# Sample outputs of the recurrent heads, moved between the contraction tiles of the last two gate products

## The chip, the cores and the metric

One core of a Trainium2 chip runs the kernel. The metric is the device time of one execution in microseconds (us). The engines are TensorE (PE in the profile, PEld its weight loads), VectorE (DVE), ScalarE (ACT), GpSimd (POOL) and SyncE (SP), which issues most transfers.

## The reference

One inference step of a one-layer decoder, for a prompt of 512 tokens and for 8 samples of 4 new tokens each (32 sample tokens, 544 in all), model width 1024. One projection feeds two groups of heads: sparse attention (8 heads) and a gated recurrence (4 heads, state 128x128). Then follow cross attention over 256 memory tokens, a SwiGLU block and a final norm. The part that matters here is the recurrence:

```
def hgrn2_mix(hq, hf, hi, hg, lb, out_g, S0):
    ...
    o, S = hgrn2_scan(q, log_f, k, v, S0)      # o_t = (q_t * decay) S_before + sum over s<=t of A[t, s] v_s
    o = rmsnorm(o, out_g.reshape(HG_HEADS, HG_DV))
    o = o * jax.nn.silu(hg.astype(jnp.float32).reshape(B, T, HG_HEADS, HG_DV))
    return o.reshape(B, T, HG_W).astype(hq.dtype), S
```

For the prompt the state starts at zero; each sample has its own starting state for each head (`state_hgrn`). The normed and gated output, joined to that of the attention, goes through the output projection `w_out`. The new sample states are outputs as well.

## The kernel before

Every engine runs a program of its own, written out by hand; semaphores order them. Activations lie feature by token, so a head's output is 128 features by 544 tokens: columns 0 to 511 the prompt, 512 to 543 the samples, four columns for each.

**PSUM.** Three ring slots of 128x1024 are used in turn by the items that `plan()` lists; TensorE opens an item (`open_item`) only when the item three places earlier has been freed. Beside the ring is HOLD, 128x1024, with a list of users of its own; `open_hold(key)` waits until all users ahead of `key` in that list have been freed. The semaphore `hold_full` counts its fillings and `hold_free` its releases.

**Split products.** A large product in full precision is made of three reduced ones: ScalarE rounds weights to a high part (`weight_hi`, L1700), VectorE or GpSimd computes the rest (`weight_lo`, L630), and TensorE adds high x high, high x low and low x high: per contraction tile six passes of 272 columns, 48 for a product of eight tiles (`split_product`, L729; the passes are L737). `split_product` calls `ready(k)` ahead of each contraction tile. The small products of the recurrence are full fp32, which the trace shows as two passes each.

**The stretch of the change**, in TensorE's order. The values product with level scores between (L1247, L1233). Then four gate products `("hg", m)`, m = 0 to 3. After the second and third come transposes of the keys (L1283), after the third and fourth the state sums of two heads each (L1297). VectorE turns the sums into prompt states (`state_scan`, L2719), which `hg_output` waits for: heads 0 and 1 for the first scan, 2 and 3 for the second. `hg_output(h)` (L1312) has seven prompt products in full fp32 (L1322, L1323), then eight products of 4 columns, each with its own 128x128 starting state as weights (L1325), and one of 32 columns that closes the samples' group (L1327), all in the ring slot of item `("o", h)`. It also waits for the transfer of the starting states (`sload`), which SyncE issues before the gate products. After the outputs, in this order: output 0, output 1, sum 0, output 2, sum 1, output 3, sum 2, tile 0 of the output projection, sum 3, and tiles 1 to 3 (`hg_sum`, L1337: the sum over a head's features of squares, in HOLD; `out_rows`, L1381). Then the normalizing rows (`rows_of_norm`, L1347), the other tiles of the projection as their operands come, and the products for the new sample states (L1356).

**The other queues**, each in its own order:
- ScalarE evacuates each gate product (L2005, L2006), splits a weight, and after the fourth writes four operand tiles (L1994) and finishes the gate's sigmoid. Then `out_squares(h)` (L2021) squares output h into `hK`. Between the squares of head 2 and head 3 it waits for the memory prompt's transfer and squares that (L2032). Then comes the root (L1688, L1689).
- VectorE, after the second scan, computes four operand rests (`mixed_lo`, L2716), the last output gate (`out_gate(3)`, L2697) and signals `gates_ready`; then `out_taken(h)` (L2743) takes each output out of the ring, times the norm's weight and the gate, and frees the slot. Between heads 2 and 3 it scales the memory prompt (L2770). After head 3 it computes the mean (L2773) and refines the root (L2194 to L2197). The later operations with HOLD are L2753 and L2759.
- GpSimd computes weight rests (L630), the samples' value diagonals (L3058), stores the prompt's state (L3086) and scales the starting states in place, `state_scaled(h)` (L3062, L3066), each after output h.
- SyncE issues the weights' transfers, waits for `gates_ready`, issues the memory prompt's (L3249) and then the next weights.

With slots in turn, output 0 takes the slot of the first state sums, output 1 that of the fourth gate product, output 2 that of the second state sums, and output 3 that of output 0.

Of the kernel before, what the change touches and what calls it, by code (L numbers as in the profile page):

```python
# [120 lines left out]
def plan():  # L121
# [194 lines left out]
    for rd in range(2):  # L316
        hold += [("Ss", rd), ("PV", rd)]
    hold += [("As",), ("osum",)] + [("rows", h) for h in range(HH)]
    hold += [("dSs", h) for h in range(HH)] + [("cS",), ("cO",)]
# [15 lines left out]
def build(nc, a, out, cat):  # L335
    ring, hold, chunk_last, chunks, splits, split_free, raws, units = plan()
    ctx = ExitStack()
    with ctx:
# [117 lines left out]
        SQN = take("hg", 2 * 1024)  # L456
        Vbd = SQN.rearrange("p (s n) -> p s n", s=2)
        osmp, orow = hsc[0:NSMP, 0:NSAW], SQN[0:NSMP, 3 * SEQ:4 * SEQ]

# [187 lines left out]
        def freed(key):  # L647
            return psum_free[ring[key] % 3]

        def side_bank(key):  # L650
# [11 lines left out]
        def _(pe):  # L662
# [623 lines left out]
            def state_sums(p):  # L1286
# [12 lines left out]
                last.then_inc(psum_full, 1)  # L1299

            for m in range(HH):
                split_product(("hg", m // 2, m % 2), open_item(("hg", m)), range(KT), OPH, OPL, nothing,
                              True, True).then_inc(psum_full, 1)
                if m == 0:
                    level_scores(7)
                elif m < 3:
                    keys_to_rows(2 * m - 2)
                    keys_to_rows(2 * m - 1)
                if m > 1:
                    state_sums(m - 2)  # L1310

            def hg_output(h):  # L1312

                hs = slice(h * HK, (h + 1) * HK)
                ps = open_item(("o", h))
                pe.wait_ge(sem("scores_done"), 1)
                pe.wait_ge(sem("state_steps"), 8 * (h // 2 + 1))
                pe.wait_ge(sload[h], 16)
                for c in range(QT):
                    cs = slice(c * P, (c + 1) * P)  # L1320
                    if c:
                        mm(ps[:, cs], Sst[:, h, c - 1, :], hQ[:, h, cs], start=True, stop=False)  # L1322
                    mm(ps[:, cs], hi[:, c, hs], AP_[:, h, cs], start=(c == 0), stop=True)  # L1323
                for b in range(DB):
                    mm(ps[:, 512 + DS * b:512 + DS * b + DS], S0[:, h, b * HK:(b + 1) * HK],  # L1325
                       hQ[:, h, SEQ + DS * b:SEQ + DS * b + DS], start=(b == 0), stop=False, skip_group_check=True)
                mm(ps[:, 512:TOK], hi[0:NSMP, QT, hs], AS_[0:NSMP, h, :], start=False, stop=True,  # L1327
                   skip_group_check=True).then_inc(psum_full, 1)

            def hg_sum(h):  # L1330

                if h == 0:
                    open_hold(("osum",))
                    pe.wait_ge(sem("values_in"), 2)
                pe.wait_ge(sem("o_squares"), h + 1)
# [331 lines left out]
        def _(act):  # L1667
# [353 lines left out]
            def out_squares(h):  # L2021

                key = ("o", h)
                full(act, key)
                fn(hK[:, h, :], slot(key)[:, 0:TOK], ACT.Square).then_inc(sem("o_squares"), 1)

            for h in range(HH):
                out_squares(h)
# [143 lines left out]
        def _(dve):  # L2172
# [570 lines left out]
            def out_taken(h):  # L2743

                key = ("o", h)
                dve.wait_ge(sem("o_squares"), h + 1)
                stt(MX[:, 4 + h, :], slot(key)[:, 0:TOK], GV[:, V_HG + h:V_HG + h + 1], hG[:, h, :], ALU.mult,
                    ALU.mult).then_inc(freed(key), 1)

            def out_scaled(h):  # L2750
# [4 lines left out]
            def state_new(h):  # L2755
# [5 lines left out]
                dve.sem_inc(sem("state_new"), 1)  # L2761

            for h in range(3):
                out_taken(h)
# [198 lines left out]
        def _(pool):  # L2963
# [98 lines left out]
            def state_scaled(h):  # L3062

                full(pool, ("o", h))
                x = S0[:, h, :].rearrange("p (b e) -> p b e", b=DB)
# [244 lines left out]
```

## Time and profile before

| what | value |
|---|---|
| median of 3 runs | 1195.51 us |
| the runs | 1194.91, 1195.51, 1202.86 us |
| the profiled execution's time | 1201.74 us |
| its span in the profile | 1199.9 us |
| mean granted TensorE clock over the span | 0.987 |
| TensorE busy | 1149.8 us, 8995 matmul instructions |
| VectorE, ScalarE, GpSimd busy | 569.5, 446.3, 350.4 us |

The span runs from the first to the last instruction of one profiled execution; moments in the rows are counted from its start. A granted clock of 1.00 is 2.4 GHz and 0.50 is 1.2 GHz. In rows that list instructions, a part in brackets says how long the engine was idle before and what ended the wait. Matmuls are pipelined, and the duration of a single one holds part of its neighbours'; the distance between starts, or the chain's pieces, tell what each costs.

### The profile page before, as it was taken

How to read it: one execution, taken by the hardware profiler on the slowest of the kernel's cores; microseconds unless marked ns; L12 is line 12 of the kernel's file. 1: busy time of each engine (PE TensorE's matmuls, PEld its weight loads, DVE VectorE, ACT ScalarE, POOL GpSimd, SP SyncE). 2: the span in 40 equal slices, each digit the busy share in tenths (PEclk: the TensorE clock that was granted, in tenths of full speed). 3: DMA queues.
4: the chain of work that ended last, by engine and by line, in shares of the span. 5: the costliest groups of instructions: out<-in, count | busy, mean ns of one | idle time of the engine just before them, and what ended most of it. 6: DMA issues, size and time to landing. Idle time of an engine off the chain costs nothing.

```text
span 1199.9 us, 20695 instructions
## 1 busy us (share of the span) xinstructions
PE 1149.8 (96%) x8995; PEld 1028.4 (86%) x8995; DVE 569.5 (47%) x781; ACT 446.3 (37%) x747; POOL 350.4 (29%) x222
## 2 busy tenths in 40 slices
PE   5999999999899999999899998999999999999997
PEld 3997564456699999779899887999999999999997
DVE  4522353777436564466630442864444444412332
ACT  6423455676452125221442333243333333311111
POOL 0242100210233163144023200434334433434441
PEclk9999999999999999889999999999999999999999
DMA  5343330420714151214672335232323232323221
GB/s 182 127 144 98 97 106 1 140 72 27 256 41 150 62 175 45 70 54 133 222 280 86 125 153 214 71 106 71 106 71 105 72 102 75 101 68 97 89 70 75
DMA packets 91393, 130.13 MB, mean 108 GB/s; under 512 B 6676, under 2 KB 78728, under 8 KB 89000
## 3 DMA queue, kind: packets, MB, share of 16 engines
q1 hardware_dynamic: 83448, 101.71, 26.0%
q0 software_dynamic: 7856, 27.11, 6.8%
q8 instruction: 71, 1.16, 0.4%
q14 instruction: 18, 0.15, 0.0%
HBM read 120.38 MB, written 12.59 MB: 111 GB/s over the span
## 4 chain that ended last, share of the span: by engine, by line
PE 87%; DVE 6%; ACT 4%; issue 1%; DMA 1%; SPq 0%; DVEq 0%; ACTq 0%
PE ring L737 47%; PE hold L839 6%; PE ring L711 5%; PE ring L1233 2%; PE ring L1148 2%; PE ring L1247 2%; PE ring L934 2%; PE ring L945 2%; PE ring L1432 1%; PE hold L965 1%; PE ring L784 1%; PE ring L1381 1%; PE ring L1495 1%; PE ring L721 1%; DVE weight_lo L630 1%
## 5 line engine op out<-in xcount | busy, mean ns | idle before, releaser
L630 POOL TENSOR_TENSOR weight_lo<-w_ring,weight_hi 128x1024 fp32r<-128x1024 f32 (+1 forms) x108 | 263.3, 2439 | 559.7 <-ACT weight_hi L1700 559.7
L1700 ACT ACTIVATE weight_hi<-w_ring 128x1024 fp32r<-128x1024 f32 (+1 forms) x135 | 140.3, 1040 | 389.1 <-PE ring L737 325.5
L737 PE MATMUL ring<-operand_hi,weight_hi 128*128 128x272 f32 (+1 forms) x1056 | 219.4, 289 | 0.3 <-ACT arena L2006 0.3
L737 PE MATMUL ring<-operand_lo,weight_hi 128*128 128x272 f32 (+1 forms) x1056 | 218.9, 288 | 0.0
L737 PE MATMUL ring<-operand_hi,weight_lo 128*128 128x272 f32 (+1 forms) x1056 | 217.7, 287 | 0.0
L737 PEld LDWEIGHTS ring<-operand_hi,weight_hi 128*128 128x128 f32 (+1 forms) x1056 | 164.6, 187 | 3.9 <-issue 2.8
L737 PEld LDWEIGHTS ring<-operand_lo,weight_hi 128*128 128x128 f32 (+1 forms) x1056 | 164.6, 187 | 0.4
L737 PEld LDWEIGHTS ring<-operand_hi,weight_lo 128*128 128x128 f32 (+1 forms) x1056 | 164.6, 186 | 0.4
L1680 ACT ACTIVATE arena<-ring 128x1024 f32<-128x1024 f32 (+9 forms) x85 | 61.2, 727 | 97.2 <-PE ring L737 55.3
L839 PE MATMUL hold<-arena,w_ring 128*128 128x504 f32 (+1 forms) x192 | 77.1, 520 | 1.2 <-DVE arena L2356 1.2
L2809 DVE TENSOR_TENSOR x_res<-x_res,ring 128x544 f32<-128x544 f32 x24 | 17.3, 720 | 119.9 <-PE ring L737 119.6
L737 PE MATMUL ring<-hidden_hi,weight_lo 128*128 128x272 f32 x352 | 72.9, 288 | 0.0
L737 PE MATMUL ring<-hidden_hi,weight_hi 128*128 128x272 f32 x352 | 72.8, 288 | 0.0
L737 PE MATMUL ring<-hidden_lo,weight_hi 128*128 128x272 f32 x352 | 72.6, 288 | 0.0
L2945 DVE TENSOR_TENSOR hidden_lo<-arena,hidden_hi 128x544 fp32r<-128x544 f32 x22 | 55.2, 2508 | 20.8 <-ACT hidden_hi L2160 20.8
L737 PEld LDWEIGHTS ring<-hidden_hi,weight_hi 128*128 128x128 f32 x352 | 55.4, 188 | 0.0
L737 PEld LDWEIGHTS ring<-hidden_lo,weight_hi 128*128 128x128 f32 x352 | 55.3, 188 | 0.0
L630 DVE TENSOR_TENSOR weight_lo<-w_ring,weight_hi 128x1024 fp32r<-128x1024 f32 (+1 forms) x27 | 32.2, 1193 | 48.5 <-ACT weight_hi L1700 47.7
L737 PEld LDWEIGHTS ring<-hidden_hi,weight_lo 128*128 128x128 f32 x352 | 55.0, 189 | 0.0
L2933 DVE TENSOR_TENSOR arena<-arena 128x544 f32<-128x544 f32 x22 | 24.1, 1094 | 50.8 <-ACT arena L1675 50.8
L1864 ACT ACTIVATE arena<-ring,small 128x128 f32<-128x128 f32 (+3 forms) x64 | 33.7, 527 | 32.2 <-PE ring L945 20.8
L1432 PE MATMUL ring<-weight_hi,mem_hi 128*128 128x256 f32 x128 | 36.9, 288 | 5.0 <-DVE weight_lo L630 5.0
(441 smaller groups left out, 2202.1 us busy)
## 6 DMA issues: line engine op xcount, KB each, us to landing
w_ring<-in_w_in SPq DMA_DIRECT2D x13, 1024.0 KB, 5.5
w_ring<-in_ffn_w_gate SPq DMA_DIRECT2D x11, 1024.0 KB
w_ring<-in_ffn_w_up SPq DMA_DIRECT2D x11, 1024.0 KB, 5.3
w_ring<-in_ffn_w_down SPq DMA_DIRECT2D x8, 1024.0 KB, 5.2
arena<-in_cache_mem_k SPq DMA_DIRECT2D x6, 1024.0 KB, 7.2
arena<-in_cache_mem_v SPq DMA_DIRECT2D x5, 1024.0 KB, 12.1
w_ring<-in_ca_wk SPq DMA_DIRECT2D x4, 1024.0 KB, 5.2
w_ring<-in_ca_wv SPq DMA_DIRECT2D x4, 1024.0 KB, 6.5
```

The costliest lines, as they stand in the source:

```text
L630: self.ops.tensor_tensor(half_of(WL, self.x, kk, cols), w, half_of(WH, self.x, kk, cols).bitcast(F32), ALU.subtract).then_inc(sem("weights ...
L711: last = mm(ps[0][:, tt * 256:(tt + 1) * 256], rows[px][:, m * KH + k, tt * P:(tt + 1) * P], w[pw][:, k, :], start=(m == 0 and k == 0 and ...
L737: last = mm(ps[0:cols, hf * 512:hf * 512 + HALF], half_of((WH, WL)[pw], x, KT, cols)[:, i, :], (xh, xl)[px][:, k, hf * HALF:(hf + 1) * HAL ...
L839: last = mm(o, w[:, k, :], v[:, m, :, e, half:half + nb], start=(k == 0), stop=(k == 15))
L934: last = mm(ps[:, g * 512:g * 512 + (i + 1) * P], qrT[rows, r, i * P:(i + 1) * P], kT[rows, s, 0:(i + 1) * P], start=True, stop=True)
L945: last = tr(ps[:, at:at + P], Pb[:, n % 2, g * 512 + k * P:g * 512 + (k + 1) * P], ident)
L1432: last = mm(ps[:, m * 256:(m + 1) * 256], (MNH, MNL)[px][:, hf * KH + k, m * P:(m + 1) * P], half_of((WH, WL)[pw], x, KH, 256)[:, k, :], s ...
L1680: fn(out_, in_, COPY).then_inc(freed(key), 1)
L1700: fn(half_of(WH, y, kk, cols), w, COPY).then_inc(sem("weights_hi"), 1)
L1864: ins = fn(Pb[:, n % 2, g * 512:g * 512 + L], ps[:, g * 512:g * 512 + L], EXP, bias=snm[:, x:x + 1], accum_out=DEN[:, i, at:at + 1])
L2933: step(tt_(t, t, fsig[:, m, :], ALU.mult))
L2945: tt_(HIDL[:, j, :], htmp, HIDH[:, j, :].bitcast(F32), ALU.subtract).then_inc(sem("hidden"), 1)
```

## The change

The sample part leaves `hg_output`. A generator `sample_outputs` computes it for all four heads in columns 272 to 399 of HOLD, as a user `("so",)` of its own between `("As",)` and `("osum",)`. It stops after every second sample of a head; with the head's closing product these are four portions for each head, 16 in all. `split_product` of the third and the fourth gate product gets `between` as its `ready`, which runs one portion ahead of each contraction tile: heads 0 and 1 in the third product, 2 and 3 in the fourth.

ScalarE copies the 128x128 result to SBUF (`osam`) ahead of its first square, and squares all heads' sample columns at once after output 0 has come; its four squares and VectorE's four takings then have 512 columns. VectorE has two new products of 128x128 (`samples_taken`) ahead of the first taking. `hg_output` no longer waits for the states' transfers, and the wait for the values moves along. `state_scaled(h)` on GpSimd waits for the samples' result as a whole, not for output h. No transfer is added or taken away.

```
-    hold += [("As",), ("osum",)] + [("rows", h) for h in range(HH)]
+    hold += [("As",), ("so",), ("osum",)] + [("rows", h) for h in range(HH)]
...
+            def sample_outputs():
+
+                open_hold(("so",))
+                for h in range(HH):
+                    pe.wait_ge(sload[h], 16)
+                    o = sample_bank()[:, h]
+                    for b in range(DB):
+                        mm(o[:, DS * b:DS * b + DS], S0[:, h, b * HK:(b + 1) * HK],
+                           hQ[:, h, SEQ + DS * b:SEQ + DS * b + DS], start=(b == 0), stop=False, skip_group_check=True)
+                        if b % 2 and b < DB - 1:
+                            yield
+                    if h == 0:
+                        pe.wait_ge(sem("values_in"), 2)
+                    last = mm(o, hi[0:NSMP, QT, h * HK:(h + 1) * HK], AS_[0:NSMP, h, :], start=False, stop=True,
+                              skip_group_check=True)
+                    if h < HH - 1:
+                        yield
+                last.then_inc(hold_full, 1)
+                yield
+
+            samples = sample_outputs()
+
+            def between(k):
+                next(samples, None)
+
             for m in range(HH):
-                split_product(("hg", m // 2, m % 2), open_item(("hg", m)), range(KT), OPH, OPL, nothing,
-                              True, True).then_inc(psum_full, 1)
+                split_product(("hg", m // 2, m % 2), open_item(("hg", m)), range(KT), OPH, OPL,
+                              between if m > 1 else nothing, True, True).then_inc(psum_full, 1)
...
-                pe.wait_ge(sload[h], 16)
...
-                    mm(ps[:, cs], hi[:, c, hs], AP_[:, h, cs], start=(c == 0), stop=True)
-                for b in range(DB):
-                    mm(ps[:, 512 + DS * b:512 + DS * b + DS], S0[:, h, b * HK:(b + 1) * HK],
-                       hQ[:, h, SEQ + DS * b:SEQ + DS * b + DS], start=(b == 0), stop=False, skip_group_check=True)
-                mm(ps[:, 512:TOK], hi[0:NSMP, QT, hs], AS_[0:NSMP, h, :], start=False, stop=True,
-                   skip_group_check=True).then_inc(psum_full, 1)
+                    last = mm(ps[:, cs], hi[:, c, hs], AP_[:, h, cs], start=(c == 0), stop=True)
+                last.then_inc(psum_full, 1)
...
-                fn(hK[:, h, :], slot(key)[:, 0:TOK], ACT.Square).then_inc(sem("o_squares"), 1)
-
+                if h == 0:
+                    act.wait_ge(hold_free, hold[("so",)] + 1)
+                    step(fn(hK[:, :, SEQ:TOK], osam, ACT.Square))
+                fn(hK[:, h, 0:SEQ], slot(key)[:, 0:SEQ], ACT.Square).then_inc(sem("o_squares"), 1)
+
+            act.wait_ge(hold_full, hold[("so",)] + 1)
+            fn(osam, sample_bank(), COPY).then_inc(hold_free, 1)
...
+            def samples_taken():
+
+                dve.wait_ge(hold_free, hold[("so",)] + 1)
+                o = MX[:, 4:4 + HH, SEQ:TOK]
+                step(tt_(o, osam, hG[:, :, SEQ:TOK], ALU.mult))
+                step(tt_(o, o, bc(GV[:, V_HG:V_HG + HH], 2, NSMP), ALU.mult))
...
+            samples_taken()
             for h in range(3):
                 out_taken(h)
...
-                full(pool, ("o", h))
+                pool.wait_ge(hold_full, hold[("so",)] + 1)
```

## Rows read from the trace of the kernel before

**Rows 1.** The page, part 4: the chain that ended last, by engine.

```profile
PE 87%; DVE 6%; ACT 4%; issue 1%; DMA 1%; SPq 0%; DVEq 0%; ACTq 0%
```

**Rows 2.** Busy time by stage: window, its length, busy us, granted clock, DMA share, GB/s.

```profile
470.00:475.00 5.00, 5.00 (x46) 4.94 (x45) 3.41 (x10) 4.94 (x9) 3.18 (x3) 1.00 0.02 3
480.00:485.00 5.00, 5.00 (x18) 3.50 (x19) 0.78 (x1) 0.62 (x1) 1.90 (x1) 0.50 1.00 301
510.00:515.00 5.00, 5.00 (x18) 3.80 (x17) 2.08 (x3) 0.66 (x1) 0.00 (x0) 0.50 0.00 0
```

**Rows 3.** The chain in order of time: start us, us, engine, line.

```profile
463.45 6.01 PE ring L737 x48
469.46 1.78 PE ring L1297 x16
...
472.81 1.68 PE ring L1325 x16
474.49 0.33 PE ring L1327 x2
...
477.75 3.21 PE ring L1325 x16
...
496.01 5.47 PE ring L1381 x42
...
501.49 1.13 PE hold L1347 x4
```

**Rows 4.** TensorE in order of time, around level scores inside a values product.

```profile
416.11 3.68 PE L1233 MATMUL ring<-arena 128*128 128x64 f32 x32
419.60 0.37 PE L1247 MATMUL ring<-weight_hi,operand_hi 128*128 128x256 f32 x1
419.80 0.28 PE L1247 MATMUL ring<-weight_hi,operand_lo 128*128 128x256 f32 x1
```

**Rows 5.** VectorE in order of time, 425 to 530 us; one row from 476 to 477.

```profile
436.34 2.64 DVE L2647 TENSOR_TENSOR arena<-arena 128x1024 f32<-128x1024 f32 x1 [4.64 <-PE ring L1233]
438.90 3.44 DVE L2648 TENSOR_TENSOR arena<-arena 128x1024 f32<-128x1024 f32 x1
...
475.34 2.41 DVE L2716 TENSOR_TENSOR operand_lo<-arena,operand_hi 128x544 fp32r<-128x544 f32 x1
...
478.31 0.71 DVE L2697 TENSOR_TENSOR arena<-arena 128x544 f32<-128x544 f32 x1
...
482.21 0.78 DVE L2747 SCALAR_TENSOR_TENSOR mix<-ring,vectors,arena 128x544 f32<-128x544 f32 x1 [2.25 <-ACT arena L2025]
...
496.36 0.71 DVE L2773 TENSOR_SCALAR mean_square<-hold 128x544 f32<-128x544 f32 x1
...
500.54 0.73 DVE L2197 TENSOR_TENSOR rstd<-rstd,arena 128x544 f32<-128x544 f32 x1
```

**Rows 6.** GpSimd in order of time, 405 to 560 us.

```profile
434.14 3.75 POOL L3058 TENSOR_TENSOR arena<-arena,cst 32x1024 f32<-32x1024 f32 x2 [0.54 <-ACT arena L1990]
437.86 3.40 POOL L630 TENSOR_TENSOR weight_lo<-w_ring,weight_hi 128x1024 fp32r<-128x1024 f32 x1
...
474.99 2.19 POOL L3066 TENSOR_TENSOR arena<-arena 128x1024 f32<-128x1024 f32 x1
481.60 1.90 POOL L3066 TENSOR_TENSOR arena<-arena 128x1024 f32<-128x1024 f32 x1 [4.42 <-PE ring L1327]
```

**Rows 7.** ScalarE in order of time, 425 to 530 us.

```profile
433.70 0.36 ACT L1990 ACTIVATE arena<-hold 32x256 f32<-32x256 f32 x1
...
475.05 0.60 ACT L2025 ACTIVATE arena<-ring 128x544 f32<-128x544 f32 x1
...
488.75 1.05 ACT L2032 ACTIVATE h_norm<-arena 128x1024 f32<-128x1024 f32 x1
```

**Rows 8.** DMA issues from 478 to 500 us: KB each, median us from issue to landing.

```profile
arena<-in_mem_prompt SPq DMA_DIRECT2D x1, 1024.0 KB, 4.9
```

**Rows 9.** One line's instructions: ns min/median/max, first and last start us, form.

```profile
L2770 DVE TENSOR_SCALAR arena<-arena,small x2: 753/1572/2390, 492.7 to 493.4; 128x1024 f32<-128x1024 f32 x2
```

More of the change, by code:

```diff
@@ L457, in build @@
         Vbd = SQN.rearrange("p (s n) -> p s n", s=2)
+        osam = hsc[:, 0:HH * NSMP].rearrange("p (h t) -> p h t", h=HH)
         osmp, orow = hsc[0:NSMP, 0:NSAW], SQN[0:NSMP, 3 * SEQ:4 * SEQ]
@@ L648, in freed, with sample_bank @@
             return psum_free[ring[key] % 3]
+        def sample_bank():
+            return HOLD[:, HALF:HALF + HH * NSMP].rearrange("p (h t) -> p h t", h=HH)
         def side_bank(key):
@@ L1333, in hg_sum @@
                     open_hold(("osum",))
-                    pe.wait_ge(sem("values_in"), 2)
                 pe.wait_ge(sem("o_squares"), h + 1)
@@ L2746, in out_taken @@
                 dve.wait_ge(sem("o_squares"), h + 1)
-                stt(MX[:, 4 + h, :], slot(key)[:, 0:TOK], GV[:, V_HG + h:V_HG + h + 1], hG[:, h, :], ALU.mult,
+                stt(MX[:, 4 + h, 0:SEQ], slot(key)[:, 0:SEQ], GV[:, V_HG + h:V_HG + h + 1], hG[:, h, 0:SEQ], ALU.mult,
                     ALU.mult).then_inc(freed(key), 1)
+            def samples_taken():
[3 more added lines that the diff above has]
+                step(tt_(o, o, bc(GV[:, V_HG:V_HG + HH], 2, NSMP), ALU.mult))
             def out_scaled(h):
```

## The prediction

> **What bounds the kernel now.** I read the page first, for the shares of the chain that ended last: TensorE carries 87% of it [rows 1]. Microseconds are to be had only where TensorE waits, where it does needless work, or where its clock is low. Next, the busy time by stage over the change's neighbourhood. In the 5 us from 470 and in those from 480 TensorE is busy throughout, but from about 474.8 to 485.5 the granted clock is near half (0.50 in the row shown, against 1.00 before it) [rows 2]. Nothing waits there, and the stretch of 10.7 us does the work of some 5.3. Last, the chain of waits in order of time [rows 3]: the fourth gate product starts at 463.45 and ends at 469.46; then the second pair of state sums (1.78 us), then per head seven prompt matmuls (14 passes; from 471.24 to 472.81 for the first head, 1.57) and the sample part: 1.68 us for eight products of 4 columns in two passes each, and 0.33 for the one that closes them. At the half clock the same 16 passes took 3.21. So the sample outputs are 4 x 2.01 = 8.05 us at full clock, all on the path, and the change moves exactly these.
>
> I call the end of the fourth product E (469.46) and give moments as E plus something. Before, the chain goes from E over the four head outputs to the sums over squares, to the mean on VectorE at 496.36 = E+26.9 [rows 5], whose refined root is ready at 501.27 (the last operation starts at 500.54), and TensorE, meanwhile in 42 passes of the output projection (5.47 us from 496.01), reaches the normalizing rows at 501.49 [rows 3]. Both arrive within 0.2 us: delaying either delays the end.
>
> **Part by part: TensorE.** Nothing is removed: 36 sample matmuls (72 passes) go from after E to before it, in 16 portions, one ahead of each contraction tile of the last two products. The products are dense (6.01 us for 48 passes, 125 ns each), so there is no hole to fill, and E moves by 8.05 us plus the cost of breaking in 16 times. The trace has one like it: where level scores stand inside a values product, the passes before and after run at 0.11 to 0.12 apart, the first after the scores is followed by a gap of 0.20 (419.60 to 419.80), and the entry costs nothing [rows 4]. I take 0.09 x 16 = 1.4. The bounds: below, each portion's four loads of weights hide under the product's passes, which would take off as much as 4 x 1.68 = 6.7 us (but the 32 passes of level scores in the same rows, 3.49 us to the next product pass or 0.109 each, hid none of theirs, so I stay near the upper end); above, twice the gap, 3. The new E' is E+9.5. The waits that it adds to TensorE (state loads, values, the freed scores region) were all met by 434 or earlier, the last of them when the values leave on ScalarE at 433.70 [rows 7].
>
> **ScalarE.** New: a copy and a square, both of 128x128 (256 columns out of the same tensor took 0.36, so 0.3 for each), and four squares shorter by 32 columns (nothing: 0.03 each). The first square stood at 475.05 = E+5.6 because the fourth product's evacuation, a weight split, four operand copies and a sigmoid precede it [rows 7]. Now it ends at E'+5.6+0.6+0.6 = E'+6.8 (its own 0.60). TensorE, without sample work, has sums and two head outputs behind it at E'+1.78+2x1.57 = E'+4.9. It waits 1.9 us in the first sum over squares. Before, the sample work covered this.
>
> **GpSimd and VectorE: where I see the loss.** Scaling of the sample state, four operations of 1.9 us on GpSimd, waited for one head output each: they started at 474.99, 481.60 and two later ones [rows 6]. Now all four wait for one event met at E', and stand in a row behind the state steps. What such a row does to VectorE is in the trace. Two VectorE products of one shape, all operands in SBUF, took 2.64 from 436.34 and 3.44 from 438.90; each ended 1.1 us after the GpSimd operation that it met (437.89, 441.26), and that second GpSimd operation itself, begun at 437.86, took 3.40, the first product's end included [rows 5, 6]. They take turns, whole instructions each. Operations with one operand in PSUM aren't touched: 0.78 at 482.21, inside GpSimd's 481.60 to 483.50. The Trainium skill says the same (SBUF — State Buffer, Who interferes with whom): the port pair that VectorE shares with GpSimd is an exclusive lock, held for a whole instruction, and it counts a VectorE instruction with two SBUF inputs among those that need it. The rule speaks against this change. Without it the sum below would be some 3.7 us less; the trace agrees [rows 5, 6].
>
> The turns, from E': GpSimd's weight split and the store go as before; its first scaling runs from +5.5 to +7.7 and holds the third operand rest (2.41 from 475.34 before as well, where the gate of its size took 0.71 alone [rows 5]), ending +8.3; second scaling to +10.1, fourth rest to +10.7; third scaling to +12.5, the last output gate to +13.05 (before E+9.55, 478.31 plus 0.71); fourth scaling to +14.9, then the two new small products (0.2 each), then head 0 is taken (0.78): E'+16.1. Two things hang on this. **Head 3's output** reuses head 0's ring slot, so TensorE, which comes there at E'+10.6, waits until +16.1. **The load of the memory prompt** is queued on SyncE behind the last gate; it needs 4.9 us from issue to landing [rows 8]. Now it is issued at E'+13.15, 3.6 later than from E, and lands about +18.1. ScalarE, in its order, must square that memory (two squares of 1.05 with a readout each, 2.3 us in all) before head 3's square. Before, it was in long before ScalarE came: the first of the two starts at 488.75 with no idle time ahead [rows 7]. Now: squares done E'+20.5, root, head 3's square E'+22.2, last sum over squares done E'+23.4 or, at half clock, +24.3.
>
> VectorE after the memory's squares: small operations 1.6 us, scaling of the memory 2 x 0.75 (one took 2.39 before, held up by GpSimd's last scaling, which is now over: 1.6 gained [rows 9]), head 3 taken, the mean at E'+24.4. Against E+26.9 that is 2.5 less, with E' 9.5 more: **+7.0 us** on VectorE's side. The half clock at 474.8 to 485.5, which the change does take away or makes harmless, is within this: nobody there would have used the time.
>
> TensorE's side: idle from +10.6 to +16.1, after which I expect half clock, as the second such stretch, 0.50 in the row from 510 to 515, came where TensorE waits between the normalizing rows [rows 2]. Its 42 passes take 5.47 at full and about 10 at half clock; begun at +24.3 and recovering half way they end near +32, where the root is there at +29.4. I take 2 of between 0 and 4. The forecast is +9 on the profiled execution: 1201.74 (span 1199.9 and 1.84 around it) to 1210.7.
>
> **From the profiled execution to the median.** The profiled one is 6.2 above the median 1195.51, and the three runs are 1194.91, 1195.51 and 1202.86, so two levels 7 apart. Without the half clock of 474.8 to 485.5 the same walk over the old order gives normalizing rows 5.1 earlier; I take it that the faster level is that. The changed kernel's time doesn't depend on that stretch, so from the median the change is 7.0+5.1+2 = +14: 1209.6. If the 6.2 lie elsewhere it is +9: 1204.5. I predict **1209**, with its own range 1204 to 1214. From no change a measurement here tells about 1%, that is 1183.5 and 1207.5.
>
> **Rivals.** (1) *The waits stay covered*: the memory's load lands before ScalarE needs it and slot 0 comes free in time. Then only the breaks count and, against the profiled run, the clock: 1201.74+1.4-5.3 = 1197.8, or 1195.5+1.4 = 1196.9; say 1197. For it: between E'+4.9 and the mean there were 22 us, of which TensorE fills 10. Against it: the order of the queues above. (2) *The turns are milder*, VectorE winning two of them: gate and load 3.7 earlier, no long idle time, no half clock: 1209-3.7-2 = 1203. (3) *Faster*: the portions' weight loads do hide (up to 6.7 us off) and the waits stay covered: 1195.5-6.7+0 = 1189. It decides where more than one load of the four in a portion runs under a product pass; the level scores speak against it. (4) *The clock falls inside the products*, because of the 4-column passes: 20 us of stretch with half of it at half clock, 5 to 8 us more on top: 1216. Against: from 470 to 475, with state sums and head 0's output, sample part and all, the clock still was 1.00 [rows 2], and two thirds of the time in the mixed stretch is dense passes. (5) That the change doesn't do what it says: the operations stand in the order described in the queues, and I give it nothing of its own.
>
> **How the numbers follow.** Forecast 0.50 (0.38 of it above 1207.5); rival 1 0.22; rival 2 0.12; rival 3 0.05 (0.02 beyond 1%); rival 4 0.11. Slower by over 1%: 0.38+0.11 = 0.49. Faster by over 1%: 0.02. Within: 0.49. The range reaches down to rival 1's middle and up to the forecast's end, leaving out rival 3, part of 1 and most of 4: 1196 to 1214.
>
> **What the changed profile would show.** Right: the third and fourth gate products 10.7 to 11 us long at full clock; the four scalings back to back, 2.5 us apart, with VectorE's operand rests and last gate between them; the memory's load issued some 13 us after the fourth product; ScalarE idle for it; TensorE waiting once near 2 us for the first square, once 4 to 6 for head 0's slot and again for head 3's square; the normalizing rows 7 to 11 us later than 501.49. Wrong: the load issued within 10 us of the product's end (the turns), products shorter than 10.3 us (loads hidden), or no idle time ahead of head 3's output.

## The result and the profile after

The changed kernel takes 1207.56 us (median of 11 runs, 1203.3 to 1213.82), against 1196.49 for the kernel before (11 runs, 1190.42 to 1202.86). The ratio is 1.0095, with an interval of 1.0074 to 1.0117: 11 us slower. The prediction was 1209, range 1196 to 1214. The profiled execution took 1213.82 (span 1212.0), 12.1 more than the profiled one before; both profiled executions are at the slow end of their kernel's runs.

Again I call the end of the fourth gate product E; it is at 479.8 now. First the page's chain by engine, for the kernel after; it answers to [rows 1].

```profile
PE 84%; DVE 8%; ACT 4%; DMA 2%; issue 1%; SPq 0%; DVEq 0%; ACTq 0%
```

TensorE lost 3% of the chain, VectorE and the DMA gained 3%: waits have come in. The chain in order of time (start us, us, engine, line) shows where, and answers to [rows 3].

```profile
455.00 0.61 PE hold L1312 x4
455.61 0.87 PE ring L741 x6
456.48 0.34 PE hold L1312 x4
456.82 0.86 PE ring L741 x6
...
482.04 2.19 ACT operand_hi L2017 x4
484.23 10.42 DVE operand_lo L2744 x4
494.65 0.65 DVE arena L2725
...
495.37 5.19 DMA arena<-in_mem_prompt
500.56 0.02 issue
500.58 1.16 ACT h_norm L2060 x2
...
504.53 1.42 DVE arena L2806 x2
505.94 0.66 DVE mix L2775
506.61 0.64 DVE mean_square L2809
...
511.64 1.15 PE hold L1370 x4
```

The sample portions (L1312) stand between tiles of six passes (L741). From E on the chain is no longer TensorE's: four operand rests, 10.42 us, then the last gate, the memory prompt's load, its squares, the mean, and TensorE's normalizing rows at 511.64, where [rows 3] has 501.49. VectorE and GpSimd in order of time, the engines' own rows (they answer to [rows 5, 6]):

```profile
484.21 0.90 DVE L2744 TENSOR_TENSOR operand_lo<-arena,operand_hi 128x544 fp32r<-128x544 f32 x1
485.03 8.34 DVE L2744 TENSOR_TENSOR operand_lo<-arena,operand_hi 128x544 fp32r<-128x544 f32 x1
...
493.30 1.35 DVE L2744 TENSOR_TENSOR operand_lo<-arena,operand_hi 128x544 fp32r<-128x544 f32 x2
```
```profile
485.33 7.45 POOL L3102 TENSOR_TENSOR arena<-arena 128x1024 f32<-128x1024 f32 x4
```

The second rest lasted 8.34 us and ended 0.6 after GpSimd's four scalings, which ran through without a break, 1.86 each; the others took 0.90 and 1.35 for two. The busy time by stage (window, length, busy us of PE, PEld, DVE, ACT, POOL, granted clock, DMA share, GB/s), to set beside [rows 2]:

```profile
490.00:495.00 5.00, 0.66 (x3) 0.11 (x1) 5.00 (x4) 0.26 (x1) 2.78 (x2) 0.83 0.00 0
495.00:500.00 5.00, 3.12 (x14) 3.06 (x14) 2.93 (x6) 0.00 (x0) 0.00 (x0) 0.50 0.69 233
500.00:505.00 5.00, 2.96 (x16) 1.51 (x14) 1.29 (x6) 3.19 (x7) 0.00 (x0) 0.99 0.77 189
```

TensorE is nearly idle from 490 to 495, at 0.50 in the next 5 us (head 3's output), and at full clock again from 500. Three waits in TensorE's own rows: 2.11 us for the first square, 6.22 for head 3's slot, 2.04 for head 3's square.

```profile
486.79 1.08 PE L1360 MATMUL hold<-arena,ones 128*32 128x272 f32 x4 [2.11 <-ACT arena L2051]
...
496.88 0.80 PE L1351 MATMUL ring<-arena 128*128 128x128 f32 x2 [6.22 <-DVE mix L2775]
...
504.24 1.10 PE L1360 MATMUL hold<-arena,ones 128*32 128x272 f32 x4 [2.04 <-ACT arena L2051]
```

**Where the time is.** Two rows give TensorE's share: from the first pass of level scores (383.7; 382.4 before) to the last of the state sums.

```profile
L1301 PE MATMUL ring<-arena x32: 273/275/348, 467.3 to 481.3; 128*128 128x128 f32 x32
```
```profile
L1297 PE MATMUL ring<-arena x32: 271/275/349, 461.4 to 471.0; 128*128 128x128 f32 x32
```

That is 97.6 us after and 88.6 before: 9.0 longer. From there to the normalizing rows it is 30.3 after and 30.5 before (511.64 less 481.3, and 501.49 less 471.0): nothing shorter, though the 8 us of sample work that stood there are gone. The rest of the difference of 12.1 us lies ahead (1.3) and behind (2.0), where the change edits nothing.

### The profile page after: what moved, and what is told of

It is laid out like the page before. It is cut to its first block, busy times and chain, and to the rows that moved or that the text cites. A ratio compares the mean times of both kernels' runs of the same rounds, so it can differ in the third digit from the quotient of the medians.

```text
span 1212.0 us, 20698 instructions
## 1 busy us (share of the span) xinstructions
PE 1150.8 (95%) x8995; PEld 1028.0 (85%) x8995; DVE 574.9 (47%) x783; ACT 446.9 (37%) x749; POOL 350.6 (29%) x222
## 4 chain that ended last, share of the span: by engine, by line
PE 84%; DVE 8%; ACT 4%; DMA 2%; issue 1%; SPq 0%; DVEq 0%; ACTq 0%
PE ring L741 46%; PE hold L843 6%; PE ring L715 5%; PE ring L1237 2%; PE ring L1152 2%; PE ring L1251 2%; PE ring L938 2%; PE ring L949 2%; PE ring L1455 1%; PE hold L969 1%; PE ring L788 1%; PE ring L1518 1%; PE ring L725 1%; DVE weight_lo L631 1%; ACT weight_hi L1723 1%
## 5 line engine op out<-in xcount | busy, mean ns | idle before, releaser
L741 PE MATMUL ring<-operand_hi,weight_hi 128*128 128x272 f32 (+1 forms) x1056 | 220.7, 290 | 0.2 <-issue 0.2
L741 PE MATMUL ring<-operand_lo,weight_hi 128*128 128x272 f32 (+1 forms) x1056 | 218.8, 288 | 0.0
L741 PE MATMUL ring<-operand_hi,weight_lo 128*128 128x272 f32 (+1 forms) x1056 | 217.7, 287 | 0.0
L741 PEld LDWEIGHTS ring<-operand_hi,weight_hi 128*128 128x128 f32 (+1 forms) x1056 | 164.5, 187 | 3.7 <-issue 2.8
L741 PEld LDWEIGHTS ring<-operand_lo,weight_hi 128*128 128x128 f32 (+1 forms) x1056 | 164.7, 187 | 0.4
L741 PEld LDWEIGHTS ring<-operand_hi,weight_lo 128*128 128x128 f32 (+1 forms) x1056 | 164.6, 186 | 0.4
L741 PE MATMUL ring<-hidden_hi,weight_lo 128*128 128x272 f32 x352 | 72.9, 288 | 0.0
L741 PE MATMUL ring<-hidden_hi,weight_hi 128*128 128x272 f32 x352 | 72.8, 288 | 0.0
L741 PE MATMUL ring<-hidden_lo,weight_hi 128*128 128x272 f32 x352 | 72.6, 288 | 0.0
L2981 DVE TENSOR_TENSOR hidden_lo<-arena,hidden_hi 128x544 fp32r<-128x544 f32 x22 | 55.2, 2511 | 20.8 <-ACT hidden_hi L2188 20.8
L741 PEld LDWEIGHTS ring<-hidden_hi,weight_hi 128*128 128x128 f32 x352 | 55.4, 188 | 0.0
L741 PEld LDWEIGHTS ring<-hidden_lo,weight_hi 128*128 128x128 f32 x352 | 55.3, 189 | 0.0
L741 PEld LDWEIGHTS ring<-hidden_hi,weight_lo 128*128 128x128 f32 x352 | 54.9, 189 | 0.0
```

Source lines behind the costliest of these rows:

```text
L741: last = mm(ps[0:cols, hf * 512:hf * 512 + HALF], half_of((WH, WL)[pw], x, KT, cols)[:, i, :], (xh, xl)[px][:, k, hf * HALF:(hf + 1) * HAL ...
L2981: tt_(HIDL[:, j, :], htmp, HIDH[:, j, :].bitcast(F32), ALU.subtract).then_inc(sem("hidden"), 1)
```

## Experiments

The moments that the text compares between these kernels are in one table. "Scores to sums" is the stretch of 88.6 and 97.6 above, taken up to the start of its last product. The next five are moments from each kernel's own E: end of the last gate, issue of the memory's load, start of its squares, start of the mean, first normalizing rows. Moments are from one profiled execution each, which can lie several us from the median (after: 1213.82, scale each: 1199.96). The ratio is to runs of the kernel before on the same chip; its medians there were 1195.65 (beside scale each, scale turns, samples block, gate first), 1194.85 (before again, before with heads first, heads first with scale each, before without state products) and 1197.32 (the last three rows). The medians of rows timed beside different ones are better compared by their ratios.

| kernel | scores to sums | gate | load | squares | mean | rows | median | ratio, interval |
|---|---|---|---|---|---|---|---|---|
| before | 88.6 | 9.5 | 9.6 | 19.3 | 26.9 | 32.0 | 1196.49 | |
| before, again | 88.6 | 9.5 | 9.6 | 19.3 | 28.2 | 33.6 | 1200.98, one run | |
| after | 97.6 | 15.5 | 15.6 | 20.8 | 26.7 | 31.8 | 1207.56 | 1.0095, 1.0074 to 1.0117 |
| scale each | 97.5 | 11.8 | 11.9 | 17.2 | 23.2 | 28.8 | 1203.41 | 1.0069, 1.0048 to 1.009 |
| scale turns | 97.5 | 15.0 | 15.1 | 20.0 | 26.0 | 31.1 | 1207.06 | 1.0082, 1.0057 to 1.0107 |
| samples block | 103.7 | 15.5 | 15.6 | 20.4 | 26.4 | 31.5 | 1212.27 | 1.0137, 1.0107 to 1.0167 |
| gate first | 97.5 | 5.3 | 5.4 | 11.2 | 23.4 | 28.7 | 1202.85 | 1.005, 1.0028 to 1.0073 |
| before, heads first | 88.7 | 5.3 | 5.4 | 14.5 | 22.1 | 27.2 | 1195.32 | 1.001, 0.9986 to 1.0034 |
| heads first, scale each | 97.6 | 5.3 | 5.4 | 10.7 | 21.2 | 26.3 | 1202.04 | 1.0058, 1.0036 to 1.0081 |
| before, no state products | 88.8 | 13.5 | 13.6 | 18.4 | 24.4 | 29.5 | 1197.12 | 1.0013, 0.9993 to 1.0034 |
| scale early | 97.5 | 7.8 | 7.9 | 13.2 | 19.2 | 24.3 | 1200.3 | 1.0035, 1.0017 to 1.0054 |
| scale early, heads first | 97.5 | 5.3 | 5.4 | 10.9 | 16.8 | 22.6 | 1197.0 | 1.0005, 0.9984 to 1.0026 |
| after, no state products | 90.6 | 15.5 | 15.5 | 20.5 | 26.5 | 31.6 | 1200.19 | 1.0033, 1.0016 to 1.0051 |

The theory after the result: GpSimd's row of four scalings, freed by one event, holds VectorE's gate and with it the memory's load. Its rivals: TensorE's stretch alone makes the loss, or the clock does.

**Scale each.** The scaling waits for its own head's output again, as before the change:

```
-                pool.wait_ge(hold_full, hold[("so",)] + 1)
+                full(pool, ("o", h))
```

> The changed kernel, but each scaling of a starting state on GpSimd waits for its head's output again, as in the kernel before. Theory Q (the loss sits in the queues behind the products: four scalings in a row hold VectorE for 7.4 us, so the last gate, the memory prompt's load and everything behind it come late): the last gate ends 9.5 to 10 us after the fourth product's end in place of 15.5, the load is issued 5 to 6 us earlier, the normalizing rows follow the product's end by 25 to 27 us in place of 31.9, and the time falls by 5 to 6.5 us, to about 1201 to 1202. Rival T (the loss is TensorE's: the breaks in the products and the idle time with its lower clock): GpSimd's waits matter for neither, the time stays within 1.5 us of the changed kernel's.

Measured 1203.41, 4.2 less than after; by the ratios it is 3.1, and their two intervals overlap. The gate came 3.7 earlier, the rows 3.0. So the row of four has a price, but less than I gave it: two scalings still bunched, since the first outputs are ready when GpSimd comes to them.

**Scale turns.** Each scaling also waits for the completion of the one ahead, so that it can't be queued behind it:

```
                 pool.wait_ge(hold_full, hold[("so",)] + 1)
+                if h:
+                    pool.wait_ge(sem("state_scaled"), h)
```

> The changed kernel, but each scaling on GpSimd also waits for the one before it to have completed. In the changed kernel's trace the four start 1.86 us apart and VectorE's operand rest waits through all of them, where I had forecast turns. If what kept VectorE out is that GpSimd's next operation was already queued behind the one before, the wait gives VectorE its turn: the row of four takes about 10 us in place of 7.45, VectorE's rests and gate come between, the gate ends near 13 us after the fourth product's end in place of 15.5, and the time falls by 2 to 2.5 us. If VectorE stays out in any case until GpSimd has nothing more to run, the four take 7.6 to 8 us and the time is the same within 1 us.

GpSimd's row took 8.93 instead of 7.45, and VectorE got one instruction in each gap. Both engines in order of time, in this kernel:

```profile
480.05 8.93 POOL L3104 TENSOR_TENSOR arena<-arena 128x1024 f32<-128x1024 f32 x4
```
```profile
482.47 2.41 DVE L2744 TENSOR_TENSOR operand_lo<-arena,operand_hi 128x544 fp32r<-128x544 f32 x1
...
487.14 2.42 DVE L2725 TENSOR_TENSOR arena<-arena 128x544 f32<-128x544 f32 x1
```

These are the turns that I had predicted for the changed kernel, at the price predicted (2.4 for each of VectorE's). But the gain of 2 to 2.5 us didn't come: 1207.06 against 1207.56, and the gate at +15.0, where I expected it near 13. The second, third and fourth rest and the gate each pay one turn. From the second rest's start to the gate's end that is 9.8 us (479.77 to 489.56); with one long wait and three short instructions behind it, it is 10.3 (485.03 to 495.30). The distinction between turns and one long wait is real in the rows and worth nothing that can be told in time.

**Samples block.** All 16 portions ahead of the third product's first tile:

```
             def between(k):
-                next(samples, None)
+                for _ in samples:
+                    pass
```

> The changed kernel with all 16 portions in one block ahead of the first tile of the third product, not one ahead of each tile. By the changed trace 16 breaks cost 1.0 to 1.3 us in all (6 passes and a portion 1.19 to 1.20 against 0.75 and 0.42). Theory Q: the two products and the block together get shorter by about 1.1 us, all of it moves the fourth product's end, and the time falls by 1 us, too little to tell. Rival T, with breaks that cost more than the rows show, or a clock that a block of 4-column products lowers: a change of 3 us or more either way.

A miss: 1212.27, 4.7 above after. The chain of this kernel and its busy time by stage:

```profile
451.97 1.88 PE hold L1312 x16
453.85 0.33 PE hold L1318 x2
454.18 3.42 PE hold L1312 x16
...
462.23 8.77 PE ring L741 x48
```
```profile
455.00:460.00 5.00, 5.00 (x24) 4.92 (x24) 0.00 (x0) 0.00 (x0) 0.00 (x0) 0.50 0.77 198
460.00:465.00 5.00, 5.00 (x22) 4.92 (x23) 0.00 (x0) 0.00 (x0) 0.00 (x0) 0.50 0.00 0
465.00:470.00 5.00, 5.00 (x32) 5.00 (x31) 0.00 (x0) 0.00 (x0) 0.00 (x0) 0.71 0.00 0
```

Two heads' sample products in one block ran at full clock, 1.88 for the second; the third took 3.42, and the dense gate product behind them 8.77, where one of the same size has 6.01 in [rows 3]. Scores to sums is 6.1 longer than with portions. The work is the same; only its distribution differs. In the changed kernel no window of these two products is below 1.00. The other executions say the same: the mean granted clock of the block's six is 0.979 to 0.984, that of after's eleven 0.984 to 0.991, and at 0.984 the block took 1210.61 and 1211.26, after 1211.22 and 1213.82.

**Gate first.** On the changed kernel, the last gate and its signal stand ahead of the four operand rests on VectorE (shown), and the gate's evacuation and sigmoid ahead of the four operand copies on ScalarE:

```
             state_scan(1)
-            for f in range(4):
-                mixed_lo(f)
             out_gate(3)
             dve.sem_inc(sem("gates_ready"), 1)
+            for f in range(4):
+                mixed_lo(f)
```

> The changed kernel, but ScalarE finishes the last gate's sigmoid ahead of the four operand copies, and VectorE computes the last gate and signals it ahead of the four operand rests. Theory Q: the signal comes some 5 us after the fourth product's end in place of 15.5, so the memory prompt is there at about 10.5; head 0 is still taken only after the rests, at about 17, so TensorE still waits 6 us for its slot, but ScalarE has squared the memory by then; head 3's square follows at 18.7 + 0.6, the last sum over squares at about 20.5, the normalizing rows at about 27 in place of 31.9. The time falls by 4 to 6 us. Rival T: no more than 1.5 us.

Measured 1202.85. The load is issued at +5.4 and landed long before it is needed, but the mean came only 3.4 earlier, since head 0 is still taken late: the four rests (10.01 us from 478.06) still stand ahead of head 0's taking, and slot 0 is freed as late as in the changed kernel.

**Before, again,** without an edit, to see how the profiled execution before stands to the median:

> The kernel before once more, for a second profile. In the first one the granted clock was near half from about 474.8 to 485.5 us, and I took it that the faster of two levels of its times lacks this. If so, a profiled time near 1195 goes with a clock of 1.00 through the four head outputs and with normalizing rows some 27 us after the fourth product's end in place of 32.0; a time near 1202 goes with the half clock there. If the levels come from elsewhere, the half clock is there at either time, and the rows follow the product by 32 us.

It took 1200.98, again above the median, with the same low clock (0.58, then 0.50):

```profile
470.00:475.00 5.00, 5.00 (x29) 5.00 (x28) 4.67 (x5) 0.52 (x2) 2.04 (x1) 0.58 0.14 53
475.00:480.00 5.00, 5.00 (x18) 3.50 (x19) 0.78 (x1) 0.62 (x1) 1.90 (x1) 0.50 1.02 306
```

No profile of an execution of before near 1195 was obtained, so this profile neither shows nor refutes that the faster level lacks this stretch.

**Heads first.** Beyond gate first, the four operand copies on ScalarE go behind the squares of head 1, and the four rests on VectorE behind the taking of head 1. Once on the kernel before, once on after together with scale each:

```
             state_scan(1)
-            for f in range(4):
-                mixed_lo(f)
             out_gate(3)
...
                 out_taken(h)
+                if h == 1:
+                    for f in range(4):
+                        mixed_lo(f)
```

> The kernel before, but with the queues reordered: ScalarE finishes the last gate's sigmoid first and writes the four operand copies after head 1's square; VectorE computes the last gate, signals it, takes heads 0 and 1, and only then computes the four operand rests. The sample outputs stay in place. Theory Q: here TensorE has work enough until about 21 us after the fourth product, so only the memory prompt's load and its squares can gain; where the clock stays up, the last sum over squares ends near +21.5 and the rows near +26.5 to +27. The time falls by 0 to 3 us, to 1193 to 1196. Rival: the order matters for nothing there, same within 1 us.

> The changed kernel with the same reordering of ScalarE and VectorE, and with each scaling on GpSimd waiting for its head. Theory Q: nearly all of the loss goes. Head 0 is taken at about 6.5 us after the fourth product, so head 3's output waits for nothing; the load is there at 10.3, squared at 12.7; the last sum over squares ends near 15 to 16, the mean near 17 and the rows at 22 to 24 in place of 31.9. With the product's end 9 us later than in the kernel before, that is the reordered kernel before plus 1 to 3 us: 1195 to 1199. It can't be faster than that one, since the sample work is TensorE's in either place. Rival T (the breaks or TensorE's clock are the loss): it stays above 1203.

On the kernel before the rows moved to +27.2, the clock stayed at 1.00 from 470 to 490, and the span was 1191.5; but over 12 runs the time is that of before (1.001).

```profile
475.00:480.00 5.00, 5.00 (x40) 4.27 (x39) 2.01 (x3) 2.14 (x4) 3.00 (x2) 1.00 1.00 324
```

On the changed kernel 1202.04, above the 1195 to 1199 that I expected: a miss. There VectorE's new product of 128x128 and GpSimd's row met instead:

```profile
479.92 5.83 DVE L2780 TENSOR_TENSOR mix<-arena 128x128 f32<-128x128 f32 x1
```
```profile
479.99 5.60 POOL L3103 TENSOR_TENSOR arena<-arena 128x1024 f32<-128x1024 f32 x3
```

A product of 0.29 us took 5.83: each of the first three outputs was there when GpSimd came to it, so "one each" was again a row. With that row out of the way (scale early, heads first, below) the normalizing rows come at +22.6 instead of +26.3, so it costs 3.7 us. By the ratios the two kernels are 6.3 apart; the other 2.6 aren't explained.

**No state products.** The 32 products of the starting states with the samples are left out, and the closing product begins the group; so the samples' outputs lack the state's part. Once in the old place (`hg_output`, shown), once in the new:

```
-                for b in range(DB):
-                    mm(ps[:, 512 + DS * b:512 + DS * b + DS], S0[:, h, b * HK:(b + 1) * HK],
-                       hQ[:, h, SEQ + DS * b:SEQ + DS * b + DS], start=(b == 0), stop=False, skip_group_check=True)
-                mm(ps[:, 512:TOK], hi[0:NSMP, QT, hs], AS_[0:NSMP, h, :], start=False, stop=True,
+                mm(ps[:, 512:TOK], hi[0:NSMP, QT, hs], AS_[0:NSMP, h, :], start=True, stop=True,
```

> The kernel before without the 32 products of starting states with queries (8 for each head; only the closing product of 32 columns stays, so the samples' outputs lack the part of their states). That is 6.7 us of TensorE's work at full clock, all on the path. If it is worth its size there, the time falls by 6 to 7 us. By theory Q the queues behind catch a part of it: the memory prompt's load comes 14.6 us after the fourth product whatever TensorE does, its squares end at 17, the mean is at 20.8 at the earliest, and the normalizing rows at about 25.8, against 27 where the clock stays up: a gain of 1 to 3 us only.

> The changed kernel without the 32 products of starting states with queries (the samples' outputs lack the part of their states; each head's closing product stays, four portions in all). In the kernel before, taking the same products away gave nothing. Here they lengthen the products, with nothing behind to hide it: the stretch from the level scores to the last state sums shortens from 97.5 to 90 us, the part behind stays as it is, and the time falls by 6.5 to 8 us. If moved work costs no more than it did in its old place, it falls by no more than 1.5 us.

These two say most. Taken out of the new place, the products give back 7.0 us of TensorE's stretch (its last sums, below) and 7.4 of the time.

```profile
L1301 PE MATMUL ring<-arena x32: 273/275/347, 459.6 to 469.2; 128*128 128x128 f32 x32
```

Taken out of the old place, where they cost 6.7 us of the chain at full clock (4 x 1.68), they give back nothing (1.0013), not even the 1 to 3 us that I had left them. The reason is in the rows of GpSimd and VectorE of the kernel before without them:

```profile
470.18 3.76 POOL L3063 TENSOR_TENSOR arena<-arena 128x1024 f32<-128x1024 f32 x2
474.23 2.05 POOL L3063 TENSOR_TENSOR arena<-arena 128x1024 f32<-128x1024 f32 x1 [0.29 <-PE ring L1324]
```
```profile
469.08 8.42 DVE L2713 TENSOR_TENSOR operand_lo<-arena,operand_hi 128x544 fp32r<-128x544 f32 x4
```

Without the sample work the outputs come faster, the scalings bunch up, the rests take 8.42 instead of 4.50 (one row of four from 473.89 in the kernel before), and the gate moves from +9.5 to +13.5. In the old place the sample work filled time that TensorE would otherwise have waited, and spaced the scalings. The queues show this in one profile each; how much the clock adds to it isn't separated.

**Scale early.** The scalings of heads 0 to 2 start as soon as their samples are computed, within the gate products, and stand on GpSimd ahead of the last weight rest. VectorE has little to do there. For this TensorE also counts `smp_o` up behind each of these heads (not shown).

```
+                if h < HH - 1:
+                    pool.wait_ge(sem("smp_o"), 2 + h + 1)
+                else:
+                    pool.wait_ge(hold_full, hold[("so",)] + 1)
...
+            lo.upto(splits[("wout", 0, 0)])
+            for h in range(HH):
+                state_scaled(h)
```

> The changed kernel, but GpSimd scales each head's starting states as soon as that head's portions are done, inside the two products, ahead of the fourth product's last weight rest in its queue (TensorE signals after each head). VectorE has little to do there. Theory Q: behind the fourth product GpSimd has nothing for 2.4 us and then only the store, so the four operand rests and the gate run at 0.7 us each: the gate ends near 7.8 us after the product in place of 15.5, the load is issued at 7.9, head 0 is taken before TensorE wants its slot, the mean comes at about 19 and the normalizing rows at about 24.3 in place of 31.9. The time falls by 6 to 8 us against the changed kernel, to 1200 to 1202. Rival T: it stays within 1.5 us of it.

> The same early scaling, and ScalarE's and VectorE's queues in the order of the reordered kernels (gate first, heads 0 and 1 taken before the operand rests). Theory Q: the load is issued at 5.4, the mean comes near 16.7, where TensorE itself reaches the last sum over squares at 14, and the rows at 21.7: 2 to 3 us better than early scaling alone, 1197.5 to 1200. Still not below the kernel before with its queues reordered: the portions lengthen the products by 8.9 us (measured in all changed kernels between the level scores and the last state sums), and all that they can free behind is 8.05.

In the first, three scalings run from 462.61 and the fourth from 471.10; the rests take 2.79 together:

```profile
476.42 2.79 DVE L2745 TENSOR_TENSOR operand_lo<-arena,operand_hi 128x544 fp32r<-128x544 f32 x4
```

The rows come at +24.3, 7.5 earlier than after, and the time is 1200.3, 7.3 less. With heads first as well it is 1197.0, the same as before (1.0005). That is the best of the moved order, and no version is faster than the kernel before beyond the noise.

## Why the prediction was right, and where it wasn't

Here E' is the end of the fourth gate product in the changed kernel, as in the prediction.

- **TensorE's stretch**: predicted 8.05 + 1.4 = 9.5, measured 9.0. After the first portion, one of four passes takes 0.34 and the six passes behind it 0.86, together 1.20, where the parts are 0.42 (a quarter of 1.68) and 0.75 (an eighth of 6.01): a break costs 0.03, and one with a head's closing product in it 0.12 (0.34 + 0.33 + 0.95 against 0.42 + 0.33 + 0.75): 12 x 0.03 + 4 x 0.12 = 0.84 for all 16, and 8.05 + 0.84 = 8.9. Weight loads hid nothing that counts. Leaving the state products out shows that the whole price is paid in this place (7.0 us of the stretch, 7.4 of the time).
- **First square**: done at E'+6.8 predicted; the sum over squares that waits for it starts at 486.79, E'+7.0, after 2.11 us of waiting where I gave 1.9.
- **The turns** are the step that failed. I had the three last operations of VectorE's row each wait one scaling and end at +13.05. In fact no turns were taken: the second rest waited for all four scalings, the gate ended at +15.5, the load was issued at +15.6 (predicted +13.15), squares +20.8 (+18.1), mean +26.7 (+24.4). Scale turns shows that turns would have given +15.0: the step was mis-sized by one turn as well, since the second rest, begun at 485.03, was caught too.
- **TensorE's tail of 2 us** at half clock in the 42 passes didn't exist: they ran at full clock (0.99 from 500, [rows 2] showed another stretch) and were done before the root. The two errors, +2.3 and -2, cancel, and that they do is luck. The rows came 10.15 later, of which 1.3 arose ahead of the scores; the remaining 8.85 stand against a forecast of 9.
- **The half clock in 474.8 to 485.5** of the kernel before, which I gave 5.1 us from the median: the change costs 11.1 there, between my 9 and 14, so the times don't bear out the 5.1, and that 1209 comes so near 1207.56 is in part luck. The size of 5 us has some support (before heads first ran through it at 1.00 with rows at +27.2, 4.8 earlier), but that kernel isn't faster over its runs.
- **Two levels 7 apart** is not what the executions show. In one kernel the time goes with the mean granted clock, and in several steps: the 69 executions of before timed beside the experiments have medians of 1194.3 us at 0.991 (20 of them), 1197.4 at 0.988 (20) and 1202.3 at 0.984 (4). After took 1203.3 and 1204.4 at 0.991 and 1205.5 to 1207.2 at 0.988 (three), so at equal clock the change costs 9 to 10 us: near the 9, not the 14. (The mean counts the changed stretch too, so this doesn't separate the clock fully.) The half clock lies in code that the change doesn't touch, too. Up to the scores the windows of 5 us add up to about 17 us of it in after, which gets there at 383.7, and to about 3 in scale early, which gets there at 376.0 (estimates from the granted clocks); between the rows and the memory's first product these 13 profiles take from 60.3 to 67.7. What makes the clock fall in one execution and not in another stays open.
- **Rivals.** Waits covered (1197) fell by the 8.34 us wait; it would take scale early and heads first to make it true. Milder turns (1203) and hidden loads (1189) didn't come: the wait was longer than any turn, and the stretch grew by more than the samples' own time. The clock inside the products (1216) was wrong for portions and right for a block: 1212.27.

Why the change doesn't pay, then: it takes 8 us off a stretch in which VectorE, GpSimd and a load set the pace, and puts them, undiminished, where TensorE has no idle time. The 8 us are not given back behind E, since the row of scalings takes their room; with the row out of the way they are (rows at +24.3 in scale early, against +32.0 before), which then offsets the 9 us ahead of E at best, and no more. So the theory stands, and the rival that TensorE's stretch alone makes the loss holds for its half: by the medians, either the products out of the stretch or the row out of VectorE's way takes some 7 of the 11 us off. For the row this is an upper figure: at a clock of 0.991 scale early took 1199.0 to 1199.9 (three executions), where after took 1203.3 and 1204.4: 4 to 5 us. I didn't run both together. As the cause of a loss, the clock holds only for the block.

The Trainium skill's page SBUF — State Buffer, Who interferes with whom, says "Issue order, not op shape, decides who blocks." The rows agree that a wait lasts for whole instructions, and go further: in a row of GpSimd instructions that wait for nothing VectorE wasn't let in between (8.34 us). The recorded starts don't show the order that the page names: VectorE's second rest began 0.30 us ahead of the scaling that it waited for (485.03, 485.33).

## What to carry to other kernels

Before moving work off a chain, ask who else ends there: take the work out altogether once, and if the time stays, moving it can hardly pay. One event that frees several instructions on GpSimd made a row here that shut VectorE out for 8 us; starting that work where VectorE has little to do helped, spacing it didn't. Small products put into a dense TensorE stream cost their own time when spread in small portions, and the clock as well when put in one block. And when executions differ by as much as the change, compare them at equal granted clock.

## What was not expected of the hardware

- Four scalings back to back took 7.45 us and VectorE's product 8.34; with a wait for completion between them 8.93, and VectorE got in after each. A VectorE product of 128x128, 0.29 us alone, took 5.83 beside three scalings.
- The sample products of four heads in a row (L1312, 64 passes, with the closing ones between): the passes ran at full speed until 454.18, after two heads, and then at the granted clock of 0.50 through the rest and through most of a dense product (8.77 us for 48 passes against 6.01). In portions of four passes between tiles of six it stayed at 1.00.
